# Two heads of a recurrence in banks of their own, and other pacing numbers, in a two-block float32 kernel

## The diff under test

In `rw_seq` the products of the two heads of a pair go to two PSUM banks (3 and 4 for the state, 5 and 6 for the output) instead of to two halves of the partitions of one bank. VectorE then takes one operation of 64 partitions for each bank where it took one of 128 partitions, for the scaling of the state and for the addition to the output. The number, shapes and order of the matmuls are as before. The pacing numbers of S5, attention and modulation are other ones for both layers.

```diff
--- before.py
+++ after.py
@@ -295,17 +295,17 @@
 
 QUADS = (("w_in", 48), ("w_pg", 0))
 
-S5_PREP = ((0, 0, 3, 7, 1, 5, 0, 3, 0),
-    (0, 2, 0, 4, 2, 6, 2, 2, 0))
-S5_RUN = ((1, 3, 1, 7, 1, 3, 1, 2),
-    (1, 5, 2, 6, 1, 3, 1, 1))
-S5_PHASE = ((18, 1),
+S5_PREP = ((0, 1, 3, 6, 1, 6, 1, 2, 0),
+    (1, 2, 2, 4, 3, 3, 3, 1, 0))
+S5_RUN = ((1, 3, 1, 6, 2, 3, 2, 1),
+    (1, 4, 3, 6, 2, 1, 1, 1))
+S5_PHASE = ((13, 5),
     (17, 2))
 S5_START = (6, 8)
-ATTENTION = ((1, 1, 3, 2, 3, 4, 4, 1, 2, 1, 1, 2, 5, 2, 1),
-    (1, 1, 2, 2, 1, 1, 4, 1, 5, 2, 3, 3, 3, 1, 2))
+ATTENTION = ((1, 2, 4, 2, 3, 2, 4, 1, 3, 1, 1, 2, 2, 2, 1),
+    (1, 1, 2, 1, 2, 2, 4, 1, 5, 2, 2, 3, 3, 2, 1))
 RWKV = (1, 3, 3, 6, 3, 4, 2, 2, 2, 1, 2, 2, 2, 4, 1)
-MOD_REST = (2, 3, 2)
+MOD_REST = (2, 2, 2)
 
 
 class Tile:
@@ -1388,12 +1388,12 @@
         if c < 7:
             for i in range(8):
                 for hd, p in enumerate(rows):
-                    x = pe.mm(B(3, 64 * i, 64, **p), V(BK + 512 * i + 64 * c, 64, **p), V(before + 64 * i, 64, **p), True, True)
+                    x = pe.mm(B(3 + hd, 64 * i, 64, **p), V(BK + 512 * i + 64 * c, 64, **p), V(before + 64 * i, 64, **p), True, True)
             x.then_inc("rw_pe", ("tf", c))
         pe.wait_ge("rw_dve", ("ys", c - 1))
         for i in range(8):
             for hd, p in enumerate(rows):
-                x = pe.mm(B(5, 32 * i, 32, **p), V(before + 64 * i, 64, **p), V(G + 256 * i + 32 * c, 32, **p), True, True)
+                x = pe.mm(B(5 + hd, 32 * i, 32, **p), V(before + 64 * i, 64, **p), V(G + 256 * i + 32 * c, 32, **p), True, True)
         x.then_inc("rw_pe", ("ty", c))
 
     def heads(bank, at, squares):
@@ -2344,14 +2344,18 @@
             dve.wait_ge("rw_act", ("y", 7))
             dve.wait_ge("rw_dve", ("af", 7))
             dve.copy(V(STS[0], 8, 64), V(AR, (512, 8), (1, 64))).then_inc("rw_dve", ("st", 0), ("ys", 0))
+        rows = [dict(p0=64 * hd, np_=64) for hd in range(2)]
         if c < 7:
             dve.wait_ge("rw_pe", ("tf", c))
-            dve.tt(V(D2, 8, 64), B(3, 0, 8, 64), V(PL + c, (8, 8), (0, 64)), MUL)
+            for hd, p in enumerate(rows):
+                dve.tt(V(D2, 8, 64, **p), B(3 + hd, 0, 8, 64, **p), V(PL + c, (8, 8), (0, 64), **p), MUL)
             dve.settle()
             dve.tt(V(after, 8, 64), V(D2, 8, 64), V(AR + 64 * c, (512, 8), (1, 64)), ADD).then_inc("rw_dve", ("st", c))
         dve.wait_ge("rw_pe", ("ty", c))
-        y = V(Y + 32 * c, (256, 8), (1, 32))
-        dve.tt(y, y, B(5, 0, 8, 32), ADD).then_inc("rw_dve", ("ys", c))
+        for hd, p in enumerate(rows):
+            y = V(Y + 32 * c, (256, 8), (1, 32), **p)
+            x = dve.tt(y, y, B(5 + hd, 0, 8, 32, **p), ADD)
+        x.then_inc("rw_dve", ("ys", c))
 
     def rw_post(i, s):
         y = V(Y + 512 * i, 512)
```

## The program it belongs to

```python
for l in range(DEPTH):                                  # first block, two layers
    mod = c_act @ w_ada[l] + b_ada[l]
    shift, scale, gate = jnp.split(mod, 3, axis=-1)
    h = rms_norm(x, norm_g[l]) * (1.0 + scale[:, None, :]) + shift[:, None, :]
    u, z_s, q, k, v, z_a = jnp.split(h @ w_in[l], splits, axis=-1)
    y_s = s5_mixer(u, ...) * jax.nn.silu(z_s)
    y_a = diff_attention(q, k, v, ...) * jax.nn.silu(z_a)
    x = x + gate[:, None, :] * (jnp.concatenate([y_s, y_a], axis=-1) @ w_out[l])
...
def step(state, inp):                                   # second block, rwkv7_scan
    r_t, w_t, k_t, v_t, kk_t, a_t = inp
    sa = jnp.einsum('bhvk,bhk->bhv', state, -kk_t)
    state = (state * w_t[:, :, None, :]
             + sa[..., None] * (kk_t * a_t)[:, :, None, :]
             + v_t[..., None] * k_t[:, :, None, :])
    y_t = jnp.einsum('bhvk,bhk->bhv', state, r_t)
    return state, y_t
```

## Baseline

| | before |
|---|---|
| median of 3 runs | 2916.61 us |
| lowest and highest | 2912.62 and 2916.66 us |
| profiled execution, its time | 2912.62 us |
| its span in the trace | 2910.7 us |
| TensorE (PE) busy | 2803.5 us, 96% |
| TensorE weight load (PEld) busy | 2601.7 us, 89% |
| VectorE (DVE) busy | 2014.5 us, 69% |
| ScalarE (ACT) busy | 1468.0 us, 50% |
| GpSimd (POOL) busy | 286.7 us, 10% |
| mean granted TensorE clock | 0.985 of full |

### Its profile

The page is one execution under the profiler, slowest core; times in us unless marked ns, Lnnn a source line. Parts: engine busy times, 40 slices in busy tenths (PEclk is TensorE's granted clock), DMA queues, the critical chain, the costliest instruction groups (busy, mean ns, idle before and its releaser), DMA issues.

```text
span 2910.7 us, 63711 instructions
## 1 busy us (share of the span) xinstructions
PE 2803.5 (96%) x27312; PEld 2601.7 (89%) x27312; DVE 2014.5 (69%) x3477; ACT 1468.0 (50%) x2406; POOL 286.7 (10%) x488
## 2 busy tenths in 40 slices
PE   6899999999999999999999999999999999999987
PEld 2578888888999999999889889999999999999987
DVE  6357878678798986765556466666888647887565
ACT  3235555455565655645444335446555445555454
POOL 0012222100123221200000010100000000000000
PEclk9799999999999999999999999999999999999999
DMA  9897888885656566555444444554555555555543
GB/s 389 303 275 267 265 280 271 297 308 173 203 171 196 171 203 195 184 176 173 134 141 144 141 134 158 173 195 160 188 181 183 189 182 181 186 178 189 184 154 111
DMA packets 168233, 580.97 MB, mean 200 GB/s; under 512 B 40272, under 2 KB 40304, under 8 KB 155536
## 3 DMA queue, kind: packets, MB, share of 16 engines
q1 hardware_dynamic: 146784, 525.40, 53.8%
q0 software_dynamic: 20592, 48.26, 5.5%
q10 hardware_dynamic: 576, 3.24, 0.3%
HBM read 554.99 MB, written 21.76 MB: 198 GB/s over the span
## 4 chain that ended last, share of the span: by engine, by line
PE 86%; DVE 6%; DMA 5%; ACT 1%; issue 1%; SPq 1%; POOL 0%; DVEq 0%; ACTq 0%
PE acc L1008 84%; DMA arena<-in_w_ada 3%; DVE arena L976 2%; PE acc L1011 2%; DVE rounded L976 1%; SPq L973 1%; DMA upper<-in_w_ada 1%; DVE upper L984 1%; DVE arena L984 0%; DVE rounded L984 0%; ACT arena L1005 0%; DVE upper L976 0%; ACT L1005 0%; ACT rounded L1005 0%; DMA arena<-in_w_outm 0%
## 5 line engine op out<-in xcount | busy, mean ns | idle before, releaser
L1008 PE MATMUL acc<-rounded 128*128 128x256 f32 x14592 | 1864.3, 287 | 19.9 <-issue 9.4
L1008 PEld LDWEIGHTS acc<-rounded 128*128 128x128 f32 x14592 | 1785.1, 192 | 92.6 <-issue 65.2
L1005 ACT ACTIVATE rounded<-arena 128x1024 fp32r<-128x1024 f32 (+1 forms) x862 | 875.4, 1022 | 704.9 <-PE acc L1008 589.8
L976 DVE TENSOR_TENSOR rounded<-arena,rounded 128x1024 fp32r<-128x1024 f32 (+1 forms) x830 | 983.8, 1198 | 249.9 <-ACT rounded L1005 249.2
L1008 PEld LDWEIGHTS acc<-upper_rounded,rounded 128*128 128x128 f32 x4656 | 560.9, 192 | 19.5 <-issue 9.0
L1008 PE MATMUL acc<-upper_rounded,rounded 128*128 128x256 f32 x4656 | 567.7, 284 | 4.1 <-DVE rounded L976 3.3
L1005 ACT ACTIVATE arena<-arena 128x256 f32<-128x256 f32 (+3 forms) x473 | 232.9, 515 | 167.3 <-DVE arena L976 102.5
L976 DVE TENSOR_TENSOR arena<-acc,arena 128x256 f32<-128x256 f32 (+5 forms) x270 | 113.5, 431 | 243.9 <-PE acc L1008 243.1
L976 DVE TENSOR_TENSOR arena<-arena 128x256 f32<-128x256 f32 (+5 forms) x455 | 233.4, 526 | 35.8 <-ACT arena L1005 27.3
L1008 PE MATMUL acc<-arena 128*32 128x512 f32 (+7 forms) x2118 | 198.2, 396 | 40.3 <-DMA arena<-in_w_ada 26.7
L984 DVE SCALAR_TENSOR_TENSOR arena<-arena 128x256 f32<-128x256 f32 (+5 forms) x465 | 205.1, 446 | 27.9 <-ACT arena L1005 19.7
(11 more groups left out here) (92 smaller groups left out, 1107.4 us busy)
## 6 DMA issues: line engine op xcount, KB each, us to landing
arena<-in_w_in SPq DMA_DIRECT2D x328, 512.0 KB, 4.9
arena<-in_w_ada SPq DMA_DIRECT2D x88, 1024.0 KB, 5.4
arena<-in_w_up SPq DMA_DIRECT2D x176, 512.0 KB, 3.8
arena<-in_w_down SPq DMA_DIRECT2D x88, 512.0 KB, 3.7
arena<-in_w_outa SPq DMA_DIRECT2D x32, 512.0 KB, 6.3
arena<-in_w_glu SPq DMA_DIRECT2D x32, 512.0 KB, 5.6
arena<-in_w_outm SPq DMA_DIRECT2D x32, 512.0 KB, 4.6
arena<-in_w_out SPq DMA_DIRECT2D x32, 512.0 KB, 3.8
```

The source lines that it names most:

```text
L976: return self.put(self.e and self.e.tensor_tensor(o, a, b, op))
L1005: return self.put(self.e and self.e.activation(o, a, f, scale=scale, **kw))
L1008: return self.put(self.e and self.e.matmul(o, l, r, start=start, stop=stop, skip_group_check=True))
```

## Timing with the edit

The edit cost 1.0% of the run time.

| | before | after |
|---|---|---|
| median of the runs | 2915.58 us | 2945.65 us |
| lowest and highest | 2912.62 and 2916.66 us | 2942.69 and 2948.33 us |
| profiled execution, its time | 2912.62 us | 2932.61 us |
| mean granted TensorE clock of it | 0.985 | 0.982 |
| TensorE busy | 2803.5 us | 2810.9 us |

The change makes the kernel slower: the ratio is 1.0102, with a 95% interval of 1.0083 to 1.0121, about 30 us (24 to 35 us by the interval). The profiled execution was the quickest of the 15 on record for the changed kernel, so the traces show 20 of the 30 us.

A forecast was written before the change was run, and what follows sets the result against it. The prediction took TensorE, kept busy by the weight stream, as the bound. It summed 2916.6 + 2.5 + 1 to about 2920 us, said 2918 us as some VectorE work may be hidden, and expected 2908 to 2926 us in 8 of 10 cases.

The forecast's parts named there:

- the price of the pacing, 1 us: Weight stream between 130 and 1200 us: one modulation rest step less makes some of six modulation-weight waits grow, 1 us in all.
- S5's change of length put at zero: S5 about eight steps longer in layer 0, nine shorter in layer 1: zero, uncertain by several us either way.
- 8.9 us for modulation weights and 1.7 us for rounded operands: TensorE's waits between 130 and 1200 us in the kernel before, six and three of them, taken as little waiting.
- TensorE would gain nothing from a second bank: Recurrence products on TensorE: columns don't set their pace and the shared bank looks like no brake, so nothing expected.
- a 64-partition operation takes as long as one of 128: VectorE in the recurrence: equal elements per partition, so 0.68 us more for the state and 0.41 us for the output each step.
- The 2.5 us for it: Recurrence: three VectorE updates of about 1 us more, partly overlapped, in the last three steps; early steps have slack.

## Looking back

### Why the prediction was wrong

The forecast was no measurable change, 2918 us within 2908 to 2926. Measured were 2945.65 us, 30 us slower than before.

**The main cause is the new pacing.** Each put alone into the kernel before, layer 0's new S5 and attention numbers cost 11.0 us, layer 1's 10.3 us, VectorE's doubled operations with the two banks 6.8 us, and the modulation's shorter rest 3.2 us (an interval that reaches zero). Together that is 31.3 us, so the parts add up to the whole of 30.1 us; each has an interval of some 3 to 4 us either way.

**Inside the pacing, the largest piece that a run isolates is a queue.** The new numbers put attention's power, which GpSimd computes, behind GpSimd's wait for an S5 scratch write (S5's taps are written to a scratch tensor by DMA and read back from it): directly for one head of layer 0 and, within 10 blocks of the weight stream, for three of layer 1. In layer 1 that order is new. In layer 0 it was there before at two heads and cost TensorE at most 0.95 us, with 14 weight blocks between the power and the transposes that need it and waits of GpSimd of 4.45 and 5.67 us; now there are 8 blocks, and the write and its read stand 4 blocks apart instead of 6. In the trace of the changed kernel that wait lasted 8.23 us, the power came at 508 us, and TensorE stood still for 6.55 us and then did its first 4 us of work at half its clock (0.50). When GpSimd alone was given the power first, with the whole change otherwise as it was, the kernel took 2932.32 us: the excess fell from 30.1 to 18.2 us, and the wait of 6.55 us was gone although the scratch write took 9.17 us there. Set against the trace of the whole change, layer 0's part got 5.9 us shorter and layer 1's 2.2 us longer, so for layer 1 the queue is argued and not shown. The Trainium skill ("PSUM — Partial Sum Buffer", section "Engine vs sequencer instructions") calls GpSimd's queue strict FIFO; the trace agrees, with a power of 0.72 us that started only after the wait of 8.23 us ahead of it.

**A second piece is S5's own scratch read.** From the scratch write to the S5 products that need its read, layer 0 has 28 weight blocks where it had 32 to 34. TensorE waits for these reads 3.4 us with the whole change and 5.0 us with layer 0's numbers alone, and not at all before.

**The step that failed was the price of the pacing, 1 us, with S5's change of length put at zero.** The new S5 and attention numbers measured 21.3 us. The prediction priced the pacing by the waits that the kernel before had, 8.9 us for modulation weights and 1.7 us for rounded operands. These hardly changed (7.5 and 1.4 us), and the modulation's shorter rest, for which the 1 us stood, measured 3.2 us alone, with an interval that holds 0 and 1 us as well. Waits that an old trace shows don't tell how much room the pieces without a wait have, and shortening their distances brought up waits that no row had shown. What should have been read as well is GpSimd's own timeline before: it already waited 121.3 us for the 32 scratch writes of S5, 3.8 us for each on average, so a piece set directly behind one of them comes late by about that much and needs that much room ahead of whoever reads it.

**Counting S5's total length was the wrong count.** The prediction set eight steps more in layer 0 against nine less in layer 1 and called it zero. Both layers got slower by about 10 us. What the traces point to is the distance between a producer and its consumer: from the scratch write to the scratch read 6 weight blocks became 4 in layer 0, and 4 became 2 in layer 1.

**The recurrence: right in mechanism, too small in size.** That TensorE would gain nothing from a second bank was right: 32 state products took 0.98 us to the start of the next burst with one bank and with two. That a 64-partition operation takes as long as one of 128 was right: 1.39 us for two where one took 0.68 us. The 2.5 us for it was mis-sized; with the banks and the doubled operations alone it measured 6.8 us (about 3 to 11 by its interval), and 8.5 us when VectorE's operations were doubled with all products left in one bank. The prediction counted only the last three steps, with overlap. But every step but the last gave VectorE about 1.15 us more, and its slack was used up by the third step: with the banks alone TensorE waited 0.37, 0.57, 2.08 and 4.19 us ahead of four of the seven steps, 7.2 us in all, where it had waited 1.84 us. The Trainium skill ("TensorEngine Tiling (Array Packing)", section "Gotcha 1: PSUM Pressure") says that different row tiles cannot access the same PSUM bank at once; the burst of products from partitions 0 to 63 and 64 to 127 was equally long in one bank and in two, so no run here shows a time that a shared bank costs.

**What stays open.** About 8 us of the pacing are not explained by the queue (the 18.2 us that are left with the power first, less 6.8 for the banks and 3.2 for the modulation). The traces show where they may lie: S5 products that wait for scratch reads, and in layer 1 about 5 us that are neither waits of TensorE nor a lower clock, in a weight stream that is cut 132 times instead of 103. That the cuts cost this is not shown; in layer 0, 15 cuts more with the modulation's shorter rest alone left the stretch as long as before (421.9 against 421.6 us). No run took these apart, and none changed S5's numbers without attention's. Nor is it shown where the 10 us lie that typical executions lose beyond what the traces show; the transfers of the S5 scratch tensor landed after 2.0 to 8.7 us within one execution, and the granted clock of the other executions was 0.978 to 0.982 against 0.982 in the profiled one, which is compatible with more such waits, but was not measured apart.

### What to carry to other kernels

Where several engines play one list in order, price a change of order by the distance from each producer to its consumer, in the queue of every engine that the chain passes, and not by the waits that the old order shows. Where a short operation that the critical engine needs stands behind a wait for a DMA on the same queue, leave room for the longest landing and not for the usual one: here the same order cost at most 0.95 us with 14 blocks of room and 6.55 us with 8 and a longer landing, and landing times varied fourfold within one execution. Splitting a VectorE operation by partitions doubled its time here, so it has to buy more than that elsewhere.

### What the runs showed of the hardware

- Two VectorE operations of 64x512 float32 took 1.39 us where one of 128x512 took 0.68 us: half the partitions saved nothing.
- The scratch transfers of S5 that GpSimd issues landed after very different times in one execution of the changed kernel: the 32 writes after 2.0 to 8.4 us, the 128 reads after 2.3 to 8.7 us, though each write moves as much as the next, and so does each read.
- While TensorE stood still for 6.55 us its clock fell to 0.50 (1.2 GHz), and its first 4 us of work behind it ran at that level, so the wait cost more than its own length.
